# A two-layer hybrid encoder step on one core: first row maxima one unit earlier, the last key's split behind the first exponentials, forgetting's high parts right behind their unit, one modulation block ahead of each low part

## The edit

The 20 early ring entries begin one unit earlier (`FOX_Q0 + 3`), three in each group for six groups and then two; from item 45 on instead of 48 the projection uses only three PSUM banks. ScalarE makes the high part of units 6 to 10 right behind their third group and stores both parts after the next unit's first group. The rows of component 0 are sent before unit 11 is evicted. The high part of unit 11 follows the first exponentials (s = 0) and its store those of s = 2. VectorE takes the ring in three portions (9, 9, 2). In layer 0 one modulation block moves ahead of the low part in steps 0 to 5, step 5 has two blocks fewer, steps 10 and 11 one more each, and the SP queue's reloads are spread over more units. The first value load moves from `first_loads` to two units later.

```diff
--- before.py
+++ after.py
@@ -159,7 +159,7 @@
 
 STACKED = [stacked(12 + z) for z in range(6)]
 P_ITEMS = 54
-P_FEW = 48
+P_FEW = 45
 OUT_ORDER = [(b, g) for b in range(6) for g in range(GROUPS)] + [(b, g) for g in range(GROUPS) for b in (6, 7)]
 UP_ORDER = [[(b, g) for b in range(FB) for g in range(GROUPS)],
             [(b, g) for g in range(GROUPS) for b in range(3)] + [(3, g) for g in range(GROUPS)]]
@@ -174,7 +174,7 @@
 FOX_Q0 = PROJ_BASE + 12
 RET_V_FREE = [MLP_BASE + 5, NU - 3, NU - 2]
 EARLY_RING = [q for q, e in enumerate(RING) if e[0] < -2]
-EARLY_UNIT = [(FOX_Q0 + 4 + y // 3, y % 3) for y, n in enumerate([4, 3, 3, 3, 3, 99]) for _ in range(n)][:len(EARLY_RING)]
+EARLY_UNIT = [(FOX_Q0 + 3 + y // 3, y % 3) for y, n in enumerate([3, 3, 3, 3, 3, 3, 99]) for _ in range(n)][:len(EARLY_RING)]
 
 
 
@@ -194,8 +194,8 @@
 
 ADA_BACK, ADA_PER = [8, 24], 6
 ADA_RET = [9 + n for n in range(8)]
-ADA_PROJ = [1, 1, 1, 1, 1, 1, 2, 2, 2, 2, 1, 0]
-ADA_MID = 9
+ADA_PROJ = [1, 1, 1, 1, 1, 1, 2, 2, 2, 2, 2, 1]
+ADA_MID = 7
 ADA_RING = 3
 ADA_SLOT = [n % ADA_SLOTS for n in range(8)] + [n % ADA_SLOTS for n in range(24)]
 ADA_LOADED = [16 * ADA_SLOT[:n + 1].count(z) for n, z in enumerate(ADA_SLOT)]
@@ -213,7 +213,7 @@
 
 
 ADA_BEHIND = ada_behind()
-ADA_AFTER = {11: range(8, 10), 12: (10,), 13: (11,), 14: range(12, 23), 15: (23, 24), 18: (25,), 19: (26,)}
+ADA_AFTER = {11: range(8, 10), 12: (10,), 13: (11,), 14: range(12, 16), 15: (16, 17), 16: (18, 19), 17: (20, 21), 18: (22, 23), 19: (24,), 20: (25, 26)}
 ADA_SPOTS = [[(1, i) for i in range(0, 24, 2)],
              [(0, i) for i in range(1, 12, 2)] + [(1, i) for i in range(2, 24, 4)],
              [(0, i) for i in range(1, 12, 2)] + [(1, i) for i in range(1, 12, 2)]]
@@ -632,8 +632,6 @@
                 sp.wait_ge(rows_in, 16)
                 for u in range(2):
                     stack_load(li, u)
-                sp.wait_ge(v_out[0], (li + 1) * 128)
-                value_load_(li, 0)
 
             def attend(li):
 
@@ -695,12 +693,14 @@
                         sp.dma_start(cond_all[:], scr_cond.unsqueeze(0).to_broadcast([128, 2, D])).then_inc(cond_in, 16)
                         for n in range(ADA_BACK[0], ADA_BACK[0] + ADA_SLOTS):
                             back_load(n)
-                    if u == FOX_Q0 + 3:
-                        first_loads(li)
                     if li == 0:
                         for n in ADA_AFTER.get(u - PROJ_BASE, ()):
                             sp.wait_ge(ada_done, 2 * n + 2)
                             back_load(n + ADA_SLOTS)
+                    if u == FOX_Q0 + 3:
+                        first_loads(li)
+                    elif u == FOX_Q0 + 5:
+                        value_load_(li, 0)
                 attend(li)
                 for u in range(8):
                     raw_load(li * NU + MLP_BASE + u, u % 2)
@@ -1162,7 +1162,7 @@
                     if y < 6:
                         pe.wait_ge(out0_kept, (li + 1) * 48)
                     else:
-                        pe.wait_ge(p_kept, item[0] - (5 if y < P_FEW + 3 else 2))
+                        pe.wait_ge(p_kept, item[0] - (5 if y < P_FEW else 2))
                     return bank_of(y)
 
                 def values(m):
@@ -1679,6 +1679,8 @@
                     act.dma_start(scr_v[li * 2 + m - 1, 0:TS, 8, :], v_st[0:TS, 8, :]).then_inc(v_out[m - 1], 16)
                     for n in range(first, first + 6):
                         p, y = divmod(n, 2)
+                        if n == 11:
+                            row_load(li, 0)
                         if y:
                             if p or li:
                                 act.wait_ge(k_out[(p - 1) % 6], (li + (p > 0)) * 48)
@@ -1693,10 +1695,12 @@
                         dst = straight if m == 2 else out32[y]
                         for g in range(GROUPS):
                             evict(dst[:, g * GW:(g + 1) * GW], GW, 128, scale)
-                            if n > first and g == 1:
-                                finish(n - 1)
-                            if n > first and g == 2:
+                            if m == 2 and n and g:
+                                (finish if g == 1 else store)(n - 1)
+                            elif m == 1 and n > 6 and g == 0:
                                 store(n - 1)
+                            elif m == 1 and n < 11 and g == 2:
+                                finish(n)
                         if m == 2:
                             act.wait_ge(p_kept, item[0])
                             if li or n:
@@ -1704,12 +1708,10 @@
                             for b in range(0, 128, 32):
                                 act.dma_start(crossed[b:b + 16, :], straight[b + 16:b + 32, :]).then_inc(rot_in, 16)
                                 act.dma_start(crossed[b + 16:b + 32, :], straight[b:b + 16, :]).then_inc(rot_in, 16)
-                row_load(li, 0)
-                finish(11)
-                store(11)
                 done()
-
-            def attend(li):
+                return lambda: finish(11), lambda: store(11)
+
+            def attend(li, last_finish, last_store):
 
                 ex, bl, pw = li * (COMPS * EXPS), li * (3 * COMPS), li * SLOTS
                 logged = [0, 0]
@@ -1784,6 +1786,10 @@
                 for s in range(SLOTS):
                     u, i = divmod(s, NP)
                     exps(s)
+                    if s == 0:
+                        last_finish()
+                    elif s == 2:
+                        last_store()
                     if s in HIGH_AT:
                         high(HIGH_AT.index(s))
                     if i == 2 and u in (5, 9, 13):
@@ -1849,8 +1855,7 @@
             for li in range(L):
                 pairs(li)
                 forget_loads(li)
-                project(li)
-                attend(li)
+                attend(li, *project(li))
                 mlp(li)
             for k in range(1, 12, 2):
                 y_store(act, k)
@@ -2277,9 +2282,12 @@
                         dve.wait_ge(rot_c, li * 6 + n + 1)
                         v.tensor_tensor(out, out, crossed[:], ALU.add).then_inc(qk32, 1)
                     w = NKEY if y else T
-                    if n in (9, 10):
-                        for q in EARLY_RING[0:4] if n == 9 else EARLY_RING[4:]:
+                    if n > 8:
+                        for q in EARLY_RING[:9] if n == 9 else EARLY_RING[9:18] if n == 10 else EARLY_RING[18:]:
                             ring(li, q, *RING[q][2:])
+                    between = ADA_BEHIND[n][:1] if li == 0 and n < 6 else ()
+                    for b in between:
+                        ada_block(b)
                     dve.wait_ge(qk_hi, li * 12 + n + 1)
                     if n >= 2 or li:
                         sem, c = (k_out, 48) if y else (q_out, 32)
@@ -2287,7 +2295,7 @@
                     v.tensor_tensor(lo32[y][:, 0:w], out32[y][:, 0:w], hi32[y][:, 0:w].bitcast(F32),
                                     ALU.subtract).then_inc(qk_lo, 1)
                     if li == 0:
-                        for b in ADA_BEHIND[n]:
+                        for b in ADA_BEHIND[n][len(between):]:
                             ada_block(b)
                 done()
```

## What the kernel has to compute

```python
def _trunk_layer(x, c, ...):                       # two layers, 1024 prompt rows and 32 sample rows
    mod = silu(c) @ w_ada + b_ada                  # "adaLN": 6 x 1024 values for each sequence
    sh1, sc1, g1, sh2, sc2, g2 = split(mod, 6)
    h = _rmsnorm(x, norm1_g) * (1.0 + sc1) + sh1
    proj = h @ w_in
    rq, rk, rv, rg, fq, fk, fv, ff, dq, dk, dv = split(proj)
    # retention (r*), forgetting attention (f*: 6 heads, causal by frame), differential attention
    # (d*: 6 heads of two components, causal by chunk; dq and dk go through _rope)
    mix = concatenate([r_out, f_out, d_out])
    x = x + g1 * (mix @ w_out)
    h = _rmsnorm(x, norm2_g) * (1.0 + sc2) + sh2
    x = x + g2 * (square(relu(h @ w_up)) @ w_down)
```

## Where the time went without the edit

| | before |
|---|---|
| median of three runs | 3504.78 us (3503.18 to 3505.64) |
| profiled execution | 3503.22 us, span 3501.4 us |
| PE busy | 3312.4 us (95%) |
| VectorE, ScalarE, GpSimd busy | 1736.1, 950.4, 875.8 us |
| the chain that ended last | PE 82%, DVE 7%, ACT's queue 4%, DMA 3% |
| PE, granted clock, DMA share in 560 to 600 us | 29.73 of 40 us, 0.83, 0.71 |
| the same in 600 to 640 us | 24.82 of 40 us, 0.74, 0.57 |
| the same in 2260 to 2297 us | 37.00 of 37 us, 1.00, 0.84 |
| the same in 2320 to 2332 us | 0.52 of 12 us, 0.65, 0.97 |

### Profiler output for the unedited kernel

One profiled execution on the slowest core, in us unless ns is written; L12 is line 12 of the kernel. 1 busy time (PEld: TensorE's weight loads), 2 busy tenths in 40 slices (PEclk: granted clock), 3 DMA queues, 4 the chain that ended last, 5 costly groups with the idle time before them and its releaser, 6 DMA issues.

```text
span 3501.4 us, 49993 instructions
## 1 busy us (share of the span) xinstructions
PE 3312.4 (95%) x19286; PEld 2967.5 (85%) x19286; DVE 1736.1 (50%) x3073; ACT 950.4 (27%) x1698; POOL 875.8 (25%) x478
## 2 busy tenths in 40 slices
PE   6999988799989999999999999989999999999998
PEld 3978887566779999999998788976677899999997
DVE  4735256564467555555583452236544733333335
ACT  3132111475342111111131310137634311111112
POOL 1312213121222223232322113222212222322321
PEclk8999998899999999999999999999999999999999
DMA  5511557633311222222222114672340111111111
GB/s 202 176 34 60 183 185 251 184 72 76 71 43 67 85 78 83 79 72 84 72 72 68 34 55 136 190 209 55 72 92 25 43 37 48 42 48 42 43 47 68
DMA packets 135684, 313.64 MB, mean 90 GB/s; under 512 B 52716, under 2 KB 73524, under 8 KB 132448
## 3 DMA queue, kind: packets, MB, share of 16 engines
q1 hardware_dynamic: 90848, 224.38, 21.5%
q10 hardware_dynamic: 44672, 87.03, 7.6%
HBM read 240.24 MB, written 57.90 MB: 85 GB/s over the span
## 4 chain that ended last, share of the span: by engine, by line
PE 82%; DVE 7%; ACTq 4%; DMA 3%; ACT 2%; issue 2%; SPq 1%; DVEq 0%; POOL 0%; POOLq 0%
PE ps L1346 19%; PE ps L1321 18%; PE ps L1262 9%; PE ps L994 6%; PE ps L1049 4%; PE ps L1239 3%; PE ps L1132 3%; PE ps L1175 3%; PE ps L1195 3%; PE ps L1297 2%; PE ps L976 2%; PE ps L1018 1%; DMA crossed<-straight 1%; DVE act_lo L2357 1%; PE ps L924 1%
## 5 line engine op out<-in xcount | busy, mean ns | idle before, releaser
L747 POOL CAST w_hi<-raw 128x1024 fp32r<-128x1024 f32 x212 | 229.4, 1082 | 2128.5 <-PEq L1352 489.4
L2170 DVE SCALAR_TENSOR_TENSOR x<-ps,mod,x 128x352 f32<-128x352 f32 (+2 forms) x768 | 354.5, 488 | 434.4 <-PE ps L1346 345.6
L750 POOL TENSOR_TENSOR w_lo<-raw,w_hi 128x1024 fp32r<-128x1024 f32 x212 | 528.7, 2494 | 36.7 <-POOL w_hi L747 36.7
L1346 PE MATMUL ps<-act_hi,w_hi 128*128 128x352 f32 x1536 | 500.9, 326 | 8.4 <-DVE act_lo L2357 8.4
L1346 PE MATMUL ps<-act_lo,w_hi 128*128 128x352 f32 x1536 | 497.9, 324 | 0.0
L1346 PE MATMUL ps<-act_hi,w_lo 128*128 128x352 f32 x1536 | 495.4, 323 | 0.0
L1321 PE MATMUL ps<-h_hi,w_hi 128*128 128x352 f32 x1344 | 434.8, 323 | 10.1 <-DVE x L2170 7.7
L1321 PE MATMUL ps<-h_lo,w_hi 128*128 128x352 f32 x1344 | 431.0, 321 | 0.0
L1321 PE MATMUL ps<-h_hi,w_lo 128*128 128x352 f32 x1344 | 431.0, 321 | 0.0
L1812 ACT ACTIVATE relu_b<-ps,consts 128x352 f32<-128x352 f32 x192 | 106.5, 555 | 1140.2 <-PE ps L1321 1120.7
L1262 PE MATMUL ps<-pT,vb 128*128 128x512 f32 (+5 forms) x1080 | 400.1, 460 | 8.5 <-ACT pT L1726 8.5
(11 more groups left out here) (220 smaller groups left out, 6091.0 us busy)
## 6 DMA issues: line engine op xcount, KB each, us to landing
raw<-in_w SPq DMA_DIRECT2D x212, 512.0 KB, 3.6
ada_next<-in_w_ada SPq DMA_DIRECT2D x48, 512.0 KB, 4.2
ada_w<-in_w_ada SPq DMA_DIRECT2D x24, 512.0 KB, 5.8
kb<-scr_k SPq DMA_DIRECT2D x36, 328.0 KB
kb<-scr_k SPq DMA_DIRECT2D x60, 164.0 KB
qb<-scr_q SPq DMA_DIRECT2D x36, 264.0 KB
ada_nat<-in_w_ada_first SPq DMA_DIRECT2D x8, 1024.0 KB, 20.7
qb<-scr_q SPq DMA_DIRECT2D x60, 132.0 KB
```

Of the source, the lines that this page charges most:

```text
L747: pool.tensor_copy(hi, raw[:, uc % 2, 0:width]).then_inc(pool_hi, 1)
L750: pool.tensor_tensor(lo, raw[:, uc % 2, 0:width], hi.bitcast(F32), ALU.subtract).then_inc(w_ready, 1)
L1346: last = mm(ps[:, i % 6, 0:GW], w[:, k * 256 + o * 128:k * 256 + o * 128 + 128], (act_lo if low else act_hi)[:, k * T + g * GW:k * T + (g ...
L2170: last = v.scalar_tensor_tensor(xs, ps[:, bank, a - g * GW:b - g * GW], gs, xs, ALU.mult, ALU.add)
```

## A guess before measuring

TensorE, its matmuls busy for 95% of the span, was taken as the bound. Gains of 21, 11 and 11 us, up to 43 us, less 10 us given back, made 33 us, so 3472 us, range 3456 to 3489 us.

## Measured

Change in run time: -0.29%.

| | before | with the change |
|---|---|---|
| median of 14 runs | 3507.59 us (3502.98 to 3510.83) | 3496.57 us (3488.59 to 3504.70) |
| ratio, 95% interval | | 0.9971 (0.9963 to 0.9980) |
| profiled execution, span | 3503.22 us, 3501.4 us | 3499.53 us, 3497.8 us |
| 400 to 560 us (layer 0): PE busy, granted clock | 146.89 us, 0.96 | 141.97 us, 0.94 |
| 560 to 640 us (layer 0): PE busy, granted clock | 54.55 us, 0.79 | 63.94 us, 0.87 |

The change gains 11 us. In the changed kernel VectorE's lines have moved: the modulation block is at 1906, the ring's reduction at 2241, the low part at 2295.

What follows compares the result with a forecast made beforehand.

Steps and rivals of the forecast that it cites:

- The wait for the first row of maxima: Between projections and attentions of both layers, TensorE waits 21.8 us for this row; an earlier ring should gain 21 us.
- The wait for late weights in layer 0: TensorE waits 11.7 us for splits of weight units queued behind reloads and the value load; 11 us should go.
- Spreading the reloads: In layer 0's SP queue, spread reloads, with the value load behind the weights, should take away 11 us of TensorE's wait.
- The slow clock behind each wait: After each pause 24 matmuls take 6.35 us, normally 3.89; five pauses fewer or shorter should give 11 us.
- Given back at the start of attention: The last key's high and low parts, between first exponentials and ring, should cost about 2.5 us in each layer.
- The next rows' DMAs, crowded by operand loads: Stacks of components 2 and 3, loading during attention, should lengthen the next rows' waits by 2 to 3 us per layer.
- The way to the other side: First operands not landed at the earlier ring, three banks, projection stalls in both layers: about 3512 us; slower by over 0.2%: 0.03.

## Review

### Why the prediction was wrong

**Outcome and main cause.** 3472 us was predicted, from 3456 to 3489; it took 3496.6 us against 3507.6 us. The direction was right and the size three times too large. The main cause is that the modulation (adaLN) part of the change gives back 16 us in layer 0: with that part undone and all else kept the kernel took 3480.7 us. This part moves blocks of modulation, which VectorE multiplies, and spreads the reloads of their weights. It was counted only as a gain, and this is the step that failed: its cost on VectorE was put at nothing. VectorE is busy for only 50% of the kernel, but in layer 0 its blocks stand between TensorE and its next PSUM bank.

- **The wait for the first row of maxima, 21 us to be gained: right.** It fell from 21.8 to 1.5 us in both layers together. The row is sent ahead of the last unit's eviction, so its DMA is covered.
- **The wait for late weights in layer 0, 11 us to be gained: right in size, half wrong in reason.** It fell from 11.7 us to nothing. The prediction put it down to the SP queue, which stood 44.8 us in reloads of modulation weights and 7.8 us in the value load. With the modulation part undone the queue stood 44.8 us as before, and only 1.8 us of the wait were left; the weight units were issued at 562.1 us, ahead of the value load, and not at 572.6 us behind it. The modulation part alone, on the kernel before, ended the wait too, at 3508.6 us, no gain. The two remedies don't add up, and the second has a price.
- **Spreading the reloads was counted as a gain: it cost some 5 us.** The prediction followed the queue and didn't ask who needs what it loads. With the spread table a block waits 4.9 us for its weights. VectorE reaches the first reductions of the ring (the early score pieces whose maxima it takes) at 582 us, 10 us after TensorE had them ready, and TensorE stands for 6.3 us. With the old table and all else changed that wait was gone and the kernel took 3491.9 us, 4.6 us less.
- **One block ahead of each low part had no term in the sum: it cost some 6 us.** The gap there, in which VectorE waits for the high part, is 1.2 to 1.4 us. Two instructions of 1.2 us don't fit into it, and with GpSimd's split beside them they took 5.4 us. The low part lies in the loop of store, crossed DMA and rotation that frees the buffer for ScalarE, and TensorE's waits on that loop rose from 11.6 to 18.0 us. With the block behind the low part again they were 13.1 us and the kernel took 3490.1 us, 6.5 us less.
- **The ring's new place behind the blocks had no term either.** A unit earlier, its reductions come right behind two modulation blocks in each step, with three banks for nine entries. TensorE waited 15.2 us at the ring in layer 0, against 4.7 us. With the last eleven blocks cut to 64 of 1024 columns it was 5.7 us, and 3480.0 us in all. With the modulation part undone it was 8.6 us, so some 4 us are the price of the earlier ring and of the last key's parts ahead of it.
- **The slow clock behind each wait, 11 us to be gained: wrong with the waits.** Five waits of 4.5 to 10.5 us in 560 to 700 us became four of 2.9 to 7.3 us. All waits of 2220 to 2400 us (layer 1) went from 12.2 to 7.0 us, but those of 400 to 700 us (layer 0) only from 45.4 to 42.1 us. Behind the 6.3 us wait the matmuls start 0.29 us apart and later 0.16 us: that is the lower level of the clock (1.2 GHz) and then the upper (2.4 GHz). 24 matmuls took 5.22 us instead of 3.84. In 560 to 640 us the granted clock rose only from 0.79 to 0.87; with the modulation part undone it was 0.91.
- **Given back at the start of attention, 5 us in two layers: right, but small for layer 0.** The wait with the last key's parts ahead of the ring is 3.0 us in layer 1, where it was 0.2 us. In layer 0 it is 6.1 us, since a modulation block was dealt to the last step as well; with the old deal of the blocks it was 3.0 us there too.
- **The next rows' DMAs, crowded by operand loads, 2 to 3 us more in each layer: too much.** These waits grew from 7.3 to 9.2 us in both layers together.
- **The way to the other side, first operands not landed and a stalled projection in both layers: it didn't come so.** No wait of TensorE for these operands is in the profile. The three banks did stall the projection, but in layer 0 alone, and behind VectorE's blocks.

Put together for layer 0 (TensorE's waits in 400 to 700 us, by the profiles): 11.6 + 11.7 + 10.5 + 6.9 + 4.7 = 45.4 us before; 18.0 + 15.2 + 7.3 + 1.0 + 0.6 = 42.1 us with the change; 12.2 + 8.6 + 2.4 + 1.8 + 0.6 + 0.5 = 26.1 us without the modulation part. The last two differ by 16 us. The medians differ by 16 us as well, though so close a match is partly luck: the two profiled executions differ by 20 us, probably since the slow matmuls behind the waits come on top. Of the 16 us, some 6.5 us are the block ahead of the low part and some 4.6 us the reload table, each uncertain by about 5 us. The runs don't split the other 5 us, which are the deal of the blocks and what the parts do to each other. And without the modulation part the change gains 26 us, not 33; the 7 us between have no run of their own.

### What to carry to other kernels

When work moves, follow every engine that its results pass through, and look at what stands in front of the waited-for instruction on the in-order engines. An engine that is half idle can still be the one that holds the next PSUM bank, so filler work belongs behind reductions and low parts, and only in gaps that are longer than the filler at its slowest. Undo a bundled change part by part: here one part was worth 26 us and the other took 16 us of it away, while alone it did nothing.

### What the runs showed of the hardware

VectorE's operations with two SBUF inputs stood here while GpSimd split a weight. A modulation instruction of 128 x 1024 takes 1.22 us alone and up to 3.4 us beside a split; a low part of 1.25 us took 3.43 us. Cut to 64 columns, the same instruction took 0.23 us alone, and 2.37 us when it started 0.1 us behind GpSimd's 2.39 us instruction, ending just after it. Started 1.04 us behind another split, it took 1.43 us and again ended 0.09 us after it. So it isn't slowed in proportion, it waits until the other ends. The Trainium skill says so in "SBUF — State Buffer", section "Who interferes with whom": the pair of ports that GpSimd and VectorE share is "an exclusive lock". The trace agrees: 2.37 us for work of 0.23 us.

Single executions of one kernel scatter by 8 to 16 us: 16 us from the fastest to the slowest of 14 with the change, and 8, 11 and 15 us in three groups of 14, 10 and 17 runs of the kernel before. No run here explains it.
